# A hybrid RG-LRU and mLSTM block on eight cores: rows, keys and heads turned by DMA from the third tile on, first state product moved, merge items reordered

## The chip, the cores and the metric

One Trainium2 chip, all 8 of its cores. Each core runs the same program on 2 of the 16 sequences and exchanges nothing with the others. The metric is the device time of the slowest core in microseconds (us), as the median of several runs. The profile shows one execution, taken on the slowest core.

## The reference, cut to what matters

```python
xn = rms_norm(x, g_pre)                          # (16, 2048, 1024)
proj = einsum("bsd,de->bse", xn, w_in)           # r_x r_z m_x m_z m_o m_i m_f gate_r gate_m
u = causal_dwconv(r_x, rg_conv_w, rg_conv_b)
h_r = rg_lru(u, headwise(u, rg_w_a) + rg_b_a, headwise(u, rg_w_x) + rg_b_x, rg_lambda)   # scan over time
y_r = h_r * silu(r_z)
c = silu(causal_dwconv(m_x, ml_conv_w, ml_conv_b))
q, k, v = headwise(c, ml_w_q), headwise(c, ml_w_k) / sqrt(256), headwise(m_x, ml_w_v)    # 4 heads of 256
# per chunk of 128 steps: num = (q k^T * w) v + e * q C ;  C = decay * C + sum(wg * k v^T)
h_m = sigmoid(m_o) * mlstm_chunkwise(q, k, v, i_pre, logf)
h_m = (layer_norm(h_m per head) * ml_norm_g + ml_skip * c) * silu(m_z)
y = sigmoid(gate_r) * (y_r @ w_branch_r) + sigmoid(gate_m) * (h_m @ w_branch_m)
out = x + rms_norm(y @ w_out, g_post)
```

## The kernel before, in words

The 4096 rows of a core are 8 tiles `t` of 512 rows (four tiles are one sequence). Activations stand channels on partitions, rows along the free axis. One pass of the main loop, a head step `P` = 4t+h, does head h of tile t: two 128-channel pieces of the RG-LRU path and one mLSTM head, in four chunks (`sub`) of 128 rows. The 32 head steps are written out by hand, once for each engine, in one order per engine; semaphores alone tie the engines together. TensorE runs ahead through six PSUM banks that it fills in turn (`NROT`), and each fill waits until the bank's last content, six fills back, has been read.

The next tile's work and the last tile's end are woven in. Each head step has 11 places, `gap(P, 0)` to `gap(P, 10)`. Through h = 0, 1, 2 they hold the 32 merge items of tile t-1 (gates `gr`, `gm` on the normed rows; branches `br`, `bm` on the two mixers' outputs yrT and ymT), one item of eight 128x512 matmuls a place. In h = 3 they hold its eight output halves `("o", t-1, sub, hf)`, from place 2 on. `GAPS_MERGE` and `GAPS_OUT` are those tables. After the last head step the last tile's merge and output stand alone.

Three things are turned (transposed) on TensorE against an identity, eight 128x128 blocks at a time into a PSUM bank:
- **rows** (`x_rows`, L343): ScalarE scales 128 input rows to bf16 (`x_scale`, into the one buffer xs), TensorE turns them, VectorE multiplies by g_pre on the way to xnT (`x_turn`, L936).
- **keys** (`keys`, L420): the conv output cbf of the head step is turned, ScalarE copies it to cb (L779). `step_a` uses it in the state product (L468), written to the banks 6 and 7, which VectorE adds into the state Cst (`state`, L1064), which ScalarE scales to Cbf (`state_read`, L796) for the next chunk's numerator.
- **heads** (`heads_back`, L428): ScalarE normalises the four chunks of the last head (`heads_scale`, L753), TensorE turns them, VectorE makes ymT from them (`heads_out`, L1103 and L1113).

In a chunk `step_a` forms the scores (L459), VectorE masks them to smT (L1047), and `step_b` forms the numerators from smT and from Cbf (L479, L483), which VectorE multiplies by the output gate and takes statistics of (L1071 to L1076). Weights stream through two rings of eight 256 KB slots (`ringH`, `ringG`), filled by DMAs that SyncE issues (`feed_h`, `feed_g`) when the slot's last use is done. SyncE also issues the input and output rows. GpSimd makes casts (cbf, ubf), small powers and the sum yT.

## Time and profile before

| | |
|---|---|
| median of 3 runs | 1539.37 us (1538.21 to 1541.38) |
| the profiled execution | 1538.17 us; span of its slowest core 1536.4 us, other cores 1530.2 to 1535.3 us |
| TensorE busy | 1434.8 us (93% of the span), 8192 matmuls |
| VectorE, ScalarE, GpSimd busy | 997.8, 1019.1 and 412.0 us |
| DMA | 243.60 MB, mean 159 GB/s |

Read it so: an engine's busy time says how much work it has, not whether it is waited for. The rows of a stretch of time show that. A matmul's recorded duration overlaps the next one's, so what a group of matmuls costs TensorE is the distance from its start to the start of what follows. The first two tiles also bring in and cast the weights; from the third on each tile takes about 182 us.

### The profile page before, as it was taken

How to read it: one execution, taken by the hardware profiler on the slowest of the kernel's cores; microseconds unless marked ns; L12 is line 12 of the kernel's file. 1: busy time of each engine (PE TensorE's matmuls, PEld its weight loads, DVE VectorE, ACT ScalarE, POOL GpSimd, SP SyncE). 2: the span in 40 equal slices, each digit the busy share in tenths (PEclk: the TensorE clock that was granted, in tenths of full speed). 3: DMA queues.
4: the chain of work that ended last, by engine and by line, in shares of the span. 5: the costliest groups of instructions: out<-in, count | busy, mean ns of one | idle time of the engine just before them, and what ended most of it. 6: DMA issues, size and time to landing. Idle time of an engine off the chain costs nothing.

```text
span 1536.4 us, 24786 instructions; the slowest of 8 cores (1530.2 to 1536.4 us)
## 1 busy us (share of the span) xinstructions
PE 1434.8 (93%) x8192; PEld 761.4 (50%) x8192; DVE 997.8 (65%) x1851; ACT 1019.1 (66%) x1687; POOL 412.0 (27%) x765
## 2 busy tenths in 40 slices
...
GB/s 185 202 174 133 115 244 236 182 183 166 220 141 133 124 198 152 131 152 90 240 151 105 171 114 216 144 131 124 182 182 131 138 111 192 117 131 164 103 207 130
DMA packets 119502, 243.60 MB, mean 159 GB/s; under 512 B 13264, under 2 KB 13776, under 8 KB 119376
## 3 DMA queue, kind: packets, MB, share of 16 engines
...
## 4 chain that ended last, share of the span: by engine, by line
PE 71%; DVE 10%; ACT 8%; POOL 5%; issue 4%; DMA 2%; DVEq 0%; POOLq 0%; SPq 0%; ACTq 0%
PE ps L335 22%; PE ps L490 13%; PE ps L504 13%; PE ps L449 6%; PE ps L514 4%; DVE s_u L1000 3%; PE ps L391 2%; PE ps L468 1%; POOL s_cbf L1353 1%; PE ps L483 1%; POOL s_rs L1373 1%; ACT s_sqj L816 1%; PE ps L412 1%; PE ps L356 1%; ACT s_hn L753 1%
## 5 line engine op out<-in xcount | busy, mean ns | idle before, releaser
L335 PE MATMUL ps<-s_xnT,s_ringH 128*128 128x512 bf16 x2048 | 473.2, 379 | 1.3 <-DVE s_to_ L1071 1.3
L335 PEld LDWEIGHTS ps<-s_xnT,s_ringH 128*128 128x128 bf16 x2048 | 198.1, 98 | 221.2 <-DVE s_to_ L1071 3.9
L490 PE MATMUL ps<-s_xnT,s_ringG 128*128 128x512 bf16 x1024 | 243.3, 381 | 12.1 <-DVE s_xnT L936 10.0
L1381 POOL TENSOR_TENSOR s_yT<-s_ty 128x512 bf16<-128x512 f32 x64 | 83.8, 1309 | 339.7 <-DVE s_ty L1125 339.7
L808 ACT ACTIVATE s_trm<-ps 128x512 f32<-128x512 f32 x128 | 76.7, 599 | 134.5 <-PE ps L490 134.5
L490 PEld LDWEIGHTS ps<-s_xnT,s_ringG 128*128 128x128 bf16 x1024 | 98.8, 98 | 120.8 <-DVE s_xnT L936 11.0
L1000 DVE SCALAR_TENSOR_TENSOR s_u<-s_rxf,s_pv,s_u 128x512 f32<-128x512 f32 x192 | 147.8, 770 | 4.5
L1347 POOL CAST s_ubf<-s_u 128x512 bf16<-128x512 f32 x64 | 39.4, 616 | 347.4 <-DVE s_u L1000 347.4
L740 ACT ACTIVATE s_szm<-ps 128x512 f32<-128x512 f32 x64 | 38.2, 597 | 137.2 <-PE ps L335 137.2
L449 PE MATMUL ps<-s_ringH,s_xnT 128*128 128x256 bf16 x1024 | 125.5, 277 | 0.0
L514 PE MATMUL ps<-s_ringG,s_yT 128*128 128x512 bf16 x512 | 118.9, 382 | 4.1 <-DVE s_ty L1144 2.6
L504 PE MATMUL ps<-s_ymT,s_ringG 128*128 128x512 bf16 x512 | 121.1, 379 | 0.2 <-DVE s_ymT L1113 0.2
L504 PE MATMUL ps<-s_yrT,s_ringG 128*128 128x512 bf16 x512 | 121.3, 380 | 0.0
L449 PEld LDWEIGHTS ps<-s_ringH,s_xnT 128*128 128x128 bf16 x1024 | 101.1, 99 | 14.1 <-issue 0.3
L1064 DVE SCALAR_TENSOR_TENSOR s_Cst<-s_Cst,s_gcol,ps 128x514 f32<-128x514 f32 x112 | 83.2, 743 | 25.1 <-ACT s_Cbf L796 24.7
L1125 DVE SCALAR_TENSOR_TENSOR s_ty<-s_trm,ps 128x512 f32<-128x512 f32 x64 | 44.0, 687 | 84.8 <-PE ps L504 84.7
L1123 DVE SCALAR_TENSOR_TENSOR s_ty<-s_trm,ps 128x512 f32<-128x512 f32 x64 | 44.0, 687 | 82.7 <-PE ps L504 75.6
L796 ACT ACTIVATE s_Cbf<-s_Cst,s_gcol 128x514 bf16<-128x514 f32 x120 | 87.1, 726 | 1.7 <-DVE s_Cst L1059 1.4
L735 ACT ACTIVATE ps<-ps 128x512 f32<-128x512 f32 x64 | 37.3, 582 | 73.2 <-PE ps L335 72.9
L1071 DVE SCALAR_TENSOR_TENSOR s_to_<-s_to_,ps 128x257 f32<-128x257 f32 x128 | 53.5, 418 | 49.6 <-PE ps L483 43.3
L514 PEld LDWEIGHTS ps<-s_ringG,s_yT 128*128 128x128 bf16 x512 | 49.8, 98 | 59.2 <-DVE s_ty L1144 3.0
L504 PEld LDWEIGHTS ps<-s_ymT,s_ringG 128*128 128x128 bf16 x512 | 49.8, 98 | 56.5 <-DVE s_ymT L1113 0.8
...
## 6 DMA issues: line engine op xcount, KB each, us to landing
s_ringH<-wbf SPq DMA_DIRECT2D x280, 256.0 KB, 2.8
s_ringG<-wbf SPq DMA_DIRECT2D x280, 256.0 KB, 2.8
s_xt<-x SPq DMA_DIRECT2D x64, 512.0 KB, 5.7
out<-s_xt SPq DMA_DIRECT2D x32, 512.0 KB, 3.6
s_ringH<-wbig POOLq DMA_DIRECT2D x40, 256.0 KB, 6.3
wbf<-s_ringH SPq DMA_DIRECT2D x40, 256.0 KB, 5.9
s_ringG<-wbig POOLq DMA_DIRECT2D x40, 256.0 KB, 8.9
wbf<-s_ringG SPq DMA_DIRECT2D x40, 256.0 KB, 8.5
```

Of the source, the lines that this page charges most:

```text
L335: i = E.do(e.matmul(bank(b), ringH[:, s, k, :], xnT[:, tb, k, :], start=k == 0, stop=k == KC - 1))
L449: i = E.do(e.matmul(bank(b)[:, s2 * 256:(s2 + 1) * 256].rearrange("p (a c) -> p a c", a=2), xnT[:, tb, k, t0:t0 + 128], ringH[:, s:s + 2, ...
L490: i = E.do(e.matmul(bank(b), ringG[:, s, k, :], xnT[:, it[1] % 3, k, :], start=k == 0, stop=k == KC - 1))
L504: i = E.do(e.matmul(bank(b), ringG[:, s, k, :], y[:, t % 2, k, :], start=k == 0, stop=k == KC - 1))
L514: i = E.do(e.matmul(bank(b).rearrange("p (a c) -> p a c", a=4), yT[:, k, sub * 128:(sub + 1) * 128], ringG[:, s - 3:s + 1, k, :], start=k ...
L796: E.do(e.activation(Cbf[:, sub % 2, :, 0:257], Cst[:, h, :, 0:257], AF.Copy, scale=gcol[:, t % 2, 32 + sub * 4 + h:33 + sub * 4 + h])).the ...
L808: E.do(e.activation(trm[:, g, :], bank(b), AF.Tanh, scale=0.5)).then_inc(emptied[b], 1)
L1000: E.do(e.scalar_tensor_tensor(u32[:, p2, :], rxf[:, p2, jj:jj + T], pv[:, PV_RCW + jj, c:c + 1], u32[:, p2, :], ALU.mult, ALU.add)).then_i ...
L1064: E.do(e.scalar_tensor_tensor(Cst[:, h, :, 0:257], Cst[:, h, :, 0:257], gcol[:, t % 2, 32 + sub * 4 + h:33 + sub * 4 + h], dc, ALU.mult, A ...
L1071: E.do(e.scalar_tensor_tensor(to_[:, sub, 0:257], to_[:, sub, 0:257], 1.0, bank(b)[:, 128:385], ALU.add, ALU.mult)).then_inc(emptied[b], 1)
L1123: E.do(e.scalar_tensor_tensor(t1m, trm[:, 0, :], 1.0, bank(b), ALU.add, ALU.mult)).then_inc(emptied[b], 1)
L1381: E.do(e.tensor_tensor(yT[:, j, :], t1m, y2, ALU.add)).then_inc(sem("y_up"), 1)
```

## The change

From tile 2 on (`TURN` = 8, so P >= 8) the three turns are made by DMAs of 128x1024 bf16 that SyncE issues (`rows_turn`, `keys_turn`, `heads_turn`), each with a semaphore of its own (x_turned, c_turned, h_turned). Only the last head step's heads are still turned by TensorE. With that:
- rows: the DMA writes the turned rows straight into xnT, and VectorE multiplies them by g_pre in place (L981 of the new file). xs is free again when the DMA has landed.
- keys: the DMA writes cb, whose layout is now [2, NSUB, 128] for each partition. ScalarE's copy is gone for P >= 8.
- heads: the DMA writes a new buffer hT; VectorE reads it there. ScalarE's `heads_scale` moves behind values, queries and the first state read; VectorE's `heads_out` moves from the start of the head step to behind the first chunk's statistics and state update.

Apart from the turns:
- the state product becomes a function `outer`. For P >= 4 the first chunk's stands behind the first chunk's numerators (`step_b`) and no longer ahead of place 2; VectorE's `state(P, 0)` moves with it.
- the merge items of a tile stand in a new order: gr0 br0 gm0, then gr(j+1) bm(j) br(j+1) gm(j+1).
- the last output half stands at place 10 instead of 9, behind the next head's convolution (`m_conv`), and VectorE takes its part of it after `r_conv(Q, 1)`, which for these steps stands ahead of `heads_shift`.
- some row loads are issued sooner; the squares of the output use xs as their scratch buffer.

```diff
-GAPS_OUT = (2, 3, 5, 6, 7, 8, 9, 9)
+GAPS_OUT = (2, 3, 5, 6, 7, 8, 9, 10)
+def merge_order(t):
+    order = [("gr", t, 0), ("br", t, 0), ("gm", t, 0)]
+    for j in range(7):
+        order += [("gr", t, j + 1), ("bm", t, j), ("br", t, j + 1), ("gm", t, j + 1)]
+    return order + [("bm", t, 7)]
...
+    def rows_by_dma(t):
+        return 4 * t >= TURN
+    def keys_by_dma(P):
+        return P >= TURN
+    def heads_by_dma(P):
+        return TURN <= P < NP - 1
...
+        def outer(P, sub):
             if not closes(P, sub):
-                for key in (("ct", P), ("v", P, sub // 2)):
-                    vb, vn = table.of[key]
+                vb, vn = table.of[("v", P, sub // 2)]
+                E.wait_ge(emptied[vb], vn)
+                if keys_by_dma(P):
+                    E.wait_ge(sem("c_turned"), 16 * (P - TURN + 1))
...
             gap(P, 2)
             step_b(P, 0)
+            if P >= 4:
+                outer(P, 0)
             gap(P, 3)
             step_a(P, 1)
+            outer(P, 1)
```

In ScalarE's head step:

```diff
             if P > 0:
-                heads_scale(P - 1)
+                if not heads_by_dma(P - 1):
+                    heads_scale(P - 1)
                 values(P)
...
             state_read(P, 0)
+            if heads_by_dma(P - 1):
+                heads_scale(P - 1)
             gap(P, 0)
```

In VectorE's:

```diff
             step_b(P, 0)
+            if P >= 4:
+                state(P, 0)
+            if heads_by_dma(P - 1):
+                heads_out(P - 1)
             gap(P, 3)
```

In SyncE's program:

```diff
+        def rows_turn(t, sub):
+            if t < NT and rows_by_dma(t):
+                E.wait_ge(sem("x_scaled"), 4 * t + sub + 1)
+                if t >= 3:
+                    look(E, ("gm", t - 3, 7))
+                E.do(e.dma_start_transpose(out=xnT[:, t % 3, :, sub * 128:(sub + 1) * 128], in_=xs[:])).then_inc(sem("x_turned"), 16)
+        def keys_turn(P):
+            E.wait_ge(sem("cbf_up"), 2 * P + 2)
+            look(E, ("pv", P - 1, 3))
+            E.do(e.dma_start_transpose(out=cb[:].rearrange("p k s c -> p (k s) c"), in_=cbf[:].rearrange("p k c -> p (k c)"))).then_inc(sem("c_turned"), 16)
+        def heads_turn(P):
+            E.wait_ge(sem("hn_up"), 4 * P + 4)
+            if P > TURN:
+                E.wait_ge(sem("h_read"), P - TURN)
+            E.do(e.dma_start_transpose(out=hT[:].rearrange("p s e c -> p (s e) c"), in_=hn[:].rearrange("p s c -> p (s c)"))).then_inc(sem("h_turned"), 16)
...
+            if keys_by_dma(P):
+                keys_turn(P)
             gap(P, 0)
...
             gap(P, 1)
+            if heads_by_dma(P - 1):
+                heads_turn(P - 1)
...
             gap(P, 5)
+            if h < 2:
+                rows_turn(t + 1, 2 * h)
...
             gap(P, 10)
+            if h < 2:
+                rows_turn(t + 1, 2 * h + 1)
```

The instructions of three engines at the start of head step 15 (h = 3 of tile 3), which stand for the other steps with turns by DMA. First TensorE before: s_mxb with s_wv is values, s_cbf with s_wM the queries, the two s_ident rows turn keys and heads, s_ubf the RG-LRU gates, s_qT with s_cbf the scores, s_wva with s_cb the state product, s_ringH with s_xnT the output gate, s_ringG with s_yT an output half, s_wva with s_smT and s_Cbf with s_qT the numerators.

```order
L401 MATMUL ps<-s_wv,s_mxb 128x256 x8
L412 MATMUL ps<-s_cbf,s_wM 128x512 x4
L420 MATMUL ps<-s_ident,s_cbf 128x128 x8
L428 MATMUL ps<-s_ident,s_hn 128x128 x8
L437 MATMUL ps<-s_ubf,s_wa 128x512
L439 MATMUL ps<-s_ubf,s_wx 128x512
L437 MATMUL ps<-s_ubf,s_wa 128x512
L439 MATMUL ps<-s_ubf,s_wx 128x512
L459 MATMUL ps<-s_qT,s_cbf 128x128 x2
L468 MATMUL ps<-s_wva,s_cb 128x257 x2
L449 MATMUL ps<-s_ringH,s_xnT 128x256 x16
L514 MATMUL ps<-s_ringG,s_yT 128x512 x8
```

And now:

```order
L422 MATMUL ps<-s_wv,s_mxb 128x256 x8
L433 MATMUL ps<-s_cbf,s_wM 128x512 x4
L462 MATMUL ps<-s_ubf,s_wa 128x512
L464 MATMUL ps<-s_ubf,s_wx 128x512
L462 MATMUL ps<-s_ubf,s_wa 128x512
L464 MATMUL ps<-s_ubf,s_wx 128x512
L484 MATMUL ps<-s_qT,s_cbf 128x128 x2
L474 MATMUL ps<-s_ringH,s_xnT 128x256 x16
L545 MATMUL ps<-s_ringG,s_yT 128x512 x8
L510 MATMUL ps<-s_wva,s_smT 128x257
L514 MATMUL ps<-s_Cbf,s_qT 128x257 x2
L499 MATMUL ps<-s_wva,s_cb 128x257 x2
```

Both rows that turn are gone, and the first state product went from behind the scores to behind the numerators.

ScalarE before, from the same place (s_hn is heads_scale, s_wva values, s_qT queries, s_cb the key copy, s_Cbf the state read, s_tr and s_ti the RG-LRU gates, s_to the output gate):

```order
L753 ACTIVATE s_hn<-s_to_,s_nmr,s_rs 128x256 x4
L764 ACTIVATE s_wva<-ps,s_gcol 128x256 x4
L773 ACTIVATE s_qT<-ps 128x512 x2
L779 ACTIVATE s_cb<-ps 128x1024
L796 ACTIVATE s_Cbf<-s_Cst,s_gcol 128x2x257
L713 ACTIVATE s_tr<-ps,s_hba 128x512
L717 ACTIVATE s_ti<-ps,s_hbx 128x512
L713 ACTIVATE s_tr<-ps,s_hba 128x512
L717 ACTIVATE s_ti<-ps,s_hbx 128x512
L785 ACTIVATE s_to_<-ps 128x2x256
```

And now:

```order
L805 ACTIVATE s_wva<-ps,s_gcol 128x256 x4
L814 ACTIVATE s_qT<-ps 128x512 x2
L839 ACTIVATE s_Cbf<-s_Cst,s_gcol 128x2x257
L794 ACTIVATE s_hn<-s_to_,s_nmr,s_rs 128x256 x4
L751 ACTIVATE s_tr<-ps,s_hba 128x512
L755 ACTIVATE s_ti<-ps,s_hbx 128x512
L751 ACTIVATE s_tr<-ps,s_hba 128x512
L755 ACTIVATE s_ti<-ps,s_hbx 128x512
L828 ACTIVATE s_to_<-ps 128x2x256
```

The key copy is gone, and heads_scale stands fourth and no longer first, still ahead of the RG-LRU gates.

VectorE before, from the same place (s_c from ps and then s_ymT are heads_out, s_u from s_ti is the RG-LRU input, s_smT the masked scores, s_Cst the state, s_gl a scan of the next tile's gates, which only h = 3 has, s_to to s_mv the first chunk's numerators and statistics):

```order
L1103 SCALAR_TENSOR_TENSOR s_c<-ps,s_pv,s_c 128x512 x2
L1113 TENSOR_TENSOR s_ymT<-s_c,s_szm 128x512 x2
L1006 SCALAR_TENSOR_TENSOR s_u<-s_ti,s_u 128x512
L1047 TENSOR_TENSOR s_smT<-ps,s_maskT 128x128
L1064 SCALAR_TENSOR_TENSOR s_Cst<-s_Cst,s_gcol,ps 128x2x257
L1006 SCALAR_TENSOR_TENSOR s_u<-s_ti,s_u 128x512
L963 SCALAR_TENSOR_TENSOR s_gl<-s_gA,s_Gext 4x512
L1071 SCALAR_TENSOR_TENSOR s_to_<-s_to_,ps 128x257
L1073 BN_STATS s_stats<-s_to_ 128x6
L1076 BN_AGGR s_mv<-s_stats 128x2
L1047 TENSOR_TENSOR s_smT<-ps,s_maskT 128x128
```

And now:

```order
L1055 SCALAR_TENSOR_TENSOR s_u<-s_ti,s_u 128x512
L1096 TENSOR_TENSOR s_smT<-ps,s_maskT 128x128
L1055 SCALAR_TENSOR_TENSOR s_u<-s_ti,s_u 128x512
L1012 SCALAR_TENSOR_TENSOR s_gl<-s_gA,s_Gext 4x512
L1120 SCALAR_TENSOR_TENSOR s_to_<-s_to_,ps 128x257
L1122 BN_STATS s_stats<-s_to_ 128x6
L1125 BN_AGGR s_mv<-s_stats 128x2
L1113 SCALAR_TENSOR_TENSOR s_Cst<-s_Cst,s_gcol,ps 128x2x257
L1157 SCALAR_TENSOR_TENSOR s_c<-s_hT,s_pv,s_c 128x512 x2
L1172 TENSOR_TENSOR s_ymT<-s_c,s_szm 128x512 x2
L1096 TENSOR_TENSOR s_smT<-ps,s_maskT 128x128
```

heads_out and the state update went from ahead of the first numerators to behind them, and now stand between these and the masking of the second chunk's scores.

## Rows read from the trace of the kernel before

**Rows 1.** The page: busy time of each engine over the span.

```profile
PE 1434.8 (93%) x8192; PEld 761.4 (50%) x8192; DVE 997.8 (65%) x1851; ACT 1019.1 (66%) x1687; POOL 412.0 (27%) x765
```

**Rows 2.** One tile's stretch: busy us (instructions), granted clock, DMA share, GB/s.

```profile
600.00:782.50 182.50, 177.17 (x1027) 94.42 (x1025) 124.66 (x232) 127.38 (x212) 44.98 (x84) 1.00 0.53 153
```

**Rows 3.** TensorE in order of time, one tile: start us, us, group [idle before].

```profile
652.03 1.90 PE L490 MATMUL ps<-s_xnT,s_ringG 128*128 128x512 bf16 x8 [1.66 <-DVE s_xnT L936]
...
697.37 0.39 PE L439 MATMUL ps<-s_ubf,s_wx 128*128 128x512 bf16 x1 [0.22 <-ACT s_wva L764]
698.16 0.38 PE L437 MATMUL ps<-s_ubf,s_wa 128*128 128x512 bf16 x1 [0.40 <-POOL s_ubf L1347]
...
699.26 0.28 PE L459 MATMUL ps<-s_qT,s_cbf 128*128 128x128 bf16 x2 [0.51 <-ACT s_cb L779]
...
740.21 1.02 PE L412 MATMUL ps<-s_cbf,s_wM 128*128 128x512 bf16 x4 [1.87 <-POOL s_cbf L1353]
```

**Rows 4.** TensorE in order of time, around one turn of keys.

```profile
604.83 0.61 PE L420 MATMUL ps<-s_ident,s_cbf 128*128 128x128 bf16 x8
605.28 1.89 PE L504 MATMUL ps<-s_ymT,s_ringG 128*128 128x512 bf16 x8
607.01 0.61 PE L428 MATMUL ps<-s_ident,s_hn 128*128 128x128 bf16 x8
```

**Rows 5.** ScalarE in order of time, start of head step 15.

```profile
693.80 2.07 ACT L753 ACTIVATE s_hn<-s_to_,s_nmr,s_rs 128x256 bf16<-128x256 f32 x4 [0.58 <-DVE s_nmr L1095]
695.78 1.54 ACT L764 ACTIVATE s_wva<-ps,s_gcol 128x256 bf16<-128x256 f32 x4
697.20 1.09 ACT L773 ACTIVATE s_qT<-ps 128x512 bf16<-128x512 f32 x2
698.16 1.05 ACT L779 ACTIVATE s_cb<-ps 128x1024 bf16<-128x1024 bf16 x1
699.06 0.76 ACT L796 ACTIVATE s_Cbf<-s_Cst,s_gcol 128x514 bf16<-128x514 f32 x1
699.68 0.71 ACT L713 ACTIVATE s_tr<-ps,s_hba 128x512 f32<-128x512 f32 x1
```

**Rows 6.** TensorE in order of time, head step 15 up to its second numerators.

```profile
694.14 1.04 PE L401 MATMUL ps<-s_wv,s_mxb 128*128 128x256 bf16 x8
...
703.10 0.27 PE L479 MATMUL ps<-s_wva,s_smT 128*128 128x257 bf16 x1
...
705.49 1.91 PE L449 MATMUL ps<-s_ringH,s_xnT 128*128 128x256 bf16 x16
707.23 0.27 PE L479 MATMUL ps<-s_wva,s_smT 128*128 128x257 bf16 x1
```

**Rows 7.** VectorE in order of time, head step 15.

```profile
701.99 0.28 DVE L1047 TENSOR_TENSOR s_smT<-ps,s_maskT 128x128 bf16<-128x128 f32 x1
702.19 0.74 DVE L1064 SCALAR_TENSOR_TENSOR s_Cst<-s_Cst,s_gcol,ps 128x514 f32<-128x514 f32 x1
...
703.45 1.27 DVE L963 TENSOR_TENSOR_SCAN s_gl<-s_gA,s_Gext 4x512 f32<-4x512 f32 x1
704.65 0.39 DVE L1071 SCALAR_TENSOR_TENSOR s_to_<-s_to_,ps 128x257 f32<-128x257 f32 x1
...
705.70 0.26 DVE L1047 TENSOR_TENSOR s_smT<-ps,s_maskT 128x128 bf16<-128x128 f32 x1
```

**Rows 8.** Groups of VectorE by line: busy, mean ns | idle before, released by.

```profile
L1103 DVE SCALAR_TENSOR_TENSOR s_c<-ps,s_pv,s_c 128x512 f32<-128x512 bf16 x64 | 45.0, 745 | 41.2 <-PE ps L428 37.0 <-POOL s_c L1358 4.2
L1113 DVE TENSOR_TENSOR s_ymT<-s_c,s_szm 128x512 bf16<-128x512 f32 x64 | 44.9, 742 | 0.0
```

**Rows 9.** DMA issues: KB each, median us to landing.

```profile
s_ringH<-wbf SPq DMA_DIRECT2D x280, 256.0 KB, 2.8
...
s_xt<-x SPq DMA_DIRECT2D x64, 512.0 KB, 5.7
...
s_ringG<-wbig POOLq DMA_DIRECT2D x40, 256.0 KB, 8.9
```

More of the change, by code:

```diff
@@ L620, in _ @@
             x_next(P, 10)
-        for j in range(8):
-            for k in ("gr", "br", "gm", "bm"):
-                if j == 0 and k == "br":
-                    heads_back(NP - 1)
-                item((k, NT - 1, j))
+        for i, it in enumerate(merge_order(NT - 1)):
+            if i == 1:
+                heads_back(NP - 1)
+            item(it)
         for sub in range(NSUB):
@@ L899, in _ @@
             gap(P, 10)
-        item(("gr", NT - 1, 0))
-        heads_scale(NP - 1)
-        for j in range(8):
-            if j > 0:
-                item(("gr", NT - 1, j))
-            item(("gm", NT - 1, j))
+        for i, it in enumerate(merge_order(NT - 1)):
+            if i == 1:
+                heads_scale(NP - 1)
+            item(it)
         for sub in range(NSUB):
@@ L1172, in _ @@
             gap(P, 0)
-            if P > 0:
+            if P > 0 and not heads_by_dma(P - 1):
                 heads_out(P - 1)
-            if t == 0 and h in (1, 2):
-                x_turn(1, 2 * h - 1)
+            if more and h in (1, 2):
+                x_turn(t + 1, 2 * h - 1)
             gap(P, 1)
@@ L1202, in _ @@
             gap(P, 6)
-            if more and t > 0 and h < 2:
-                x_turn(t + 1, 2 * h)
             step_a(P, 2)
@@ L1218, in _ @@
             gap(P, 8)
-            if t == 0 and h < 2:
-                x_turn(1, 2 * h)
+            if more and h < 2:
+                x_turn(t + 1, 2 * h)
             if outs:
```

110 lines of the change are left out of this document (73 added, 37 removed).

## The prediction, written before the changed kernel was run

> **What bounds the kernel now.** I read the page first, then one tile by its stretch of time, then TensorE's idle places in that tile, and last the three engines at the start of a head step. The page says that TensorE is busy for 93% of the span and no other engine for more than 66% [rows 1]. In a tile past the start it is 177.2 of 182.5 us, at the full clock, with the DMA engines at about half [rows 2]. So each instruction that leaves TensorE is worth its own length, as long as TensorE doesn't wait for others instead. The idle places of one tile are few and come back in every tile at the same instructions [rows 3]: 1.66 us before the first merge item of h = 1, three of together 1.13 us at the start of h = 3, and 1.87 us before the queries of the next tile.
>
> **What leaves TensorE.** Eight turns take from 604.83 to 605.28, 0.45 us [rows 4]. By DMA are then 24 groups of rows (six tiles of four), 24 of keys (P = 8 to 31) and 23 of heads (P = 8 to 30). 71 x 0.445 = **-31.6 us**.
>
> **What stalls go.**
> - The 1.66 us is a bank that VectorE empties late: the merge item's bank, six fills back, holds the turned rows, which VectorE reaches only behind `r_conv` [rows 3]. With rows by DMA that bank is gone. Six tiles (t = 1 to 6): **-10.0**.
> - The 1.87 us: the queries wait for GpSimd's cast of cbf [rows 3], which starts behind the convolution and the powers of the output. One output half of eight matmuls, 1.73 us (605.28 to 607.01 [rows 4]), now stands between convolution and queries, and its powers stand behind the cast. Six times, taken as gone: **-11.2**.
> - At the start of h = 3 TensorE waits for ScalarE's values, for GpSimd's ubf and for ScalarE's key copy [rows 3]. For P = 11 to 27 the key copy is gone and `r_conv(Q, 1)` is earlier: 5 x 1.13 = **-5.7**. What takes their place is counted next.
>
> Together -58.5.
>
> **What waits come.** I set the new order on a clock that starts where TensorE starts values, with the distances of the rows. ScalarE starts values at 0.75. It takes 1.42 for values (695.78 to 697.20), 0.96 for queries, 0.62 for the state read and 1.98 for heads_scale, and about 0.57 for each gate after it [rows 5]. The 0.90 of the key copy (698.16 to 699.06) is gone, but heads_scale has moved from ahead of TensorE's values to behind them, and so ScalarE reaches the first RG-LRU gate at 5.7, or at 6.2 behind a merge gate. Before it did so at 699.68 - 694.14 = 5.5 [rows 5, 6]. TensorE meanwhile comes 0.9 us sooner.
>
> - h = 0 to 2: TensorE: values 0.87, queries 0.87, merge item 1.73, gates 0.44, item 1.73, gates 0.44 = 6.1. The scores' bank is the one of the merge gate (ScalarE done 6.4): 0.3 wait. The output gate's bank is that of the first RG-LRU gate (done 6.95): 0.5 wait. 0.8 x 17 head steps = **+13.6**.
> - h = 3 has no merge items at places 0 and 1, so TensorE is there at 2.6. The scores wait for the queries' copy, until 3.3 (0.7). The first output half wants the bank of the first RG-LRU gate at 5.15, which ScalarE empties at about 6.45 (1.3). The numerators follow at 8.2. VectorE, masked by the gates, has done its two inputs at 8.85 and the scan for the next tile at 10.05 (1.20). Statistics take 1.05 (704.65 to 705.70), the state 0.7 [rows 7]: 11.75. The second state product wants the banks 6 and 7 at 10.6, gets them at 11.8 (1.2), and heads_out, four instructions of 0.74 that follow each other at about 0.66 [rows 8], ends at 14.4, the second mask at 14.7. TensorE wants that mask at 13.75, after 1.74 of output gate (705.49 to 707.23 [rows 6]): 0.95 more. Sum 4.2; second numerators at 14.7, before at 707.23 - 694.14 = 13.1 [rows 6]. Five head steps: **+21.0**. P = 31 has no scan: **+2.9**.
> - The moved state product alone: in h = 1, 2 a branch item ahead of the statistics makes the state end at 12.9, TensorE wants the banks at 12.8: 0.2 x 12. In P = 5 to 7 about 0.4 each. **+3.6**. Its cover is place 3 (1.73 us); without an item there the whole 1.8 us of statistics and state would show.
>
> Together +41.1, so 58.5 - 41.1 = **-17.4 us**.
>
> **The DMAs themselves.** No row shows a turn by DMA. The bounds: no quicker than a plain copy of the same 256 KB from SyncE, 2.8 us to landing; at the other end the slowest kind of that size, 8.9 [rows 9]. It cuts its data finer than a plain copy, so I take the row of the transfer twice as large, 5.7. What it may take before TensorE sees it:
> - heads: issued at 5.9 in h = 3 (heads_scale ends at 5.8), wanted by VectorE at 11.75: 5.9 us. In h = 2, 1, 0 the issue is behind place 1 at 6.2, and with VectorE's slack ahead of the second mask the budgets are 6.5, 7.1 and 7.3.
> - rows: the odd ones, issued behind place 10, may take about 7; the even ones are issued behind place 5 and read behind place 8, with more room.
> - keys: about 8, with the product moved; TensorE is their only reader.
>
> At 5.7 all fit, barely. At 2.8 nothing more is won, since VectorE comes no sooner. Beyond, each us costs 1 us in each of 6, 12, 18 and at last 23 head steps. At 8.9: 3.0 x 6 + 2.4 x 6 + 1.8 x 6 + 1.6 x 5 = 51 us. Break-even is at about 7.4.
>
> SyncE issues in order, and behind each turn are weight loads. They cover themselves: a slot is refilled a ring of eight uses ahead, and DMAs are busy for 0.53 [rows 2]. Twelve turns a tile at the 5.7 us of the row would at most add 68 us of 182 to it if each filled all engines. If that cover were gone TensorE would wait on ringG or ringH, which no row of one tile shows.
>
> Of turns by DMA the Trainium skill speaks twice. "Advanced Engine Details and Errata", section X-Bar Transpose (TRN2), has them as fast as regular DMAs: 2.8 us here, and the sum stays -17.4. No run here shows it yet. "VectorE: DVE Perf Modes", section on the three transpose paths, gives 1309 ns for one 128x128 block by DMA against 390 ns on TensorE; this trace has 0.056 us a block for TensorE in a row of eight (0.45 / 8 [rows 4]), so its figures are of single blocks. If eight blocks took eight times its DMA figure, an estimate by that page, a turn would take 10.5 us, and the time would be near 1610.
>
> **Sum.** The profiled execution took 1538.2 us (span 1536.4), so it would take 1520.8. The median of the runs is 1.2 above it: **1522 us**.
>
> **The rivals.**
> - **A. As summed**, turns land within about 7 us: 1510 to 1535. 45%.
> - **B. The turns land late** (this ends slower). Place: VectorE stands at heads_out, and behind it in its queue is the mask that TensorE's second numerators need. Decides from 7.4 us on; at 8.9 us it gives 1522 + 51 = 1573. For it: a finer-cut transfer on the same rings as weight loads that were just issued; 8.9 and 5.7 stand in the rows. Against: DMA at half load. 24%. Beside it, the page "VectorE: DVE Perf Modes" of the Trainium skill (same section as above) would have a turn take 10.5 us, by the estimate given there.
> - **C. The waits I charge don't come in full**, because ScalarE and VectorE catch up where my clock has them in a fixed chain. With half of the 41: 1522 - 20 = 1502. For it: both engines are busy for only two thirds. 14%.
> - **D. It moves the bound but not the time**: the long VectorE chain of h = 3 (statistics, state, heads_out, mask) costs in every head step about what it costs in h = 3. One us more in 17 head steps gives 1522 + 17 = 1539. For it: margins of 0.1 to 0.9 us in h = 0 to 2 on my clock. 17%, half of it within 0.2% (3 us, about what a measurement of this kernel can tell).
>
> Faster: A, C and a part of D (0.04): 0.63. Same 0.09. Slower: B and the rest of D: 0.28. Range 1498 to 1573: it holds A, D, most of C and the part of B up to the row of 8.9.
>
> **What would show it.** TensorE: the turns' matmuls fall from 768 to 200; no wait of L521 for VectorE in h = 1; no wait of the queries for GpSimd at a tile's start; in h = 3 waits for ScalarE's gate, for s_Cst and for s_smT that sum to about 4 us. DMA issues: the turns' us to landing, below 6. VectorE's idle time before reading s_hT near nothing. If that idle is several us in each head step, B holds. I am wrong too if SyncE itself is held by issuing a turn and weight loads come late, or if TensorE's clock falls behind a wait of over 2 us.

## The result, and the profile after

| | before | after |
|---|---|---|
| median | 1539.29 us (1537.50 to 1625.08, 21 runs) | 1544.12 us (1536.79 to 1742.84, 21 runs) |
| ratio of the runs, 95% interval | | 1.0028 [1.0015, 1.004] |
| spans of the eight cores, mean over the runs (before: those beside the first experiments) | 1533.6 us, slowest 3.0 above | 1531.0 us, slowest 10.4 above |

The change makes the kernel slower by 0.28%, where 1522 us and faster had been forecast. The third row of the table already says that there are two results in one. The mean core is 2.6 us faster. The slowest of the eight, which is the metric, stands 10.4 us above the mean instead of 3.0. (The medians, here and below, are over all runs; ratios, means and scatter leave out the runs in which a whole die ran at a lower clock, and without these the medians are up to 1.7 us lower.)

The profiled execution took 1539.6 us. The page of its slowest core, core 5, where before it was [rows 1]:

```profile
PE 1416.0 (92%) x7624; PEld 728.9 (47%) x7624; DVE 1000.6 (65%) x1851; ACT 996.9 (65%) x1663; POOL 421.7 (27%) x765
```

568 matmuls are gone, as forecast, and TensorE's busy share fell: it waits more. One tile's stretch, as in [rows 2]:

```profile
600.00:782.50 182.50, 175.58 (x943) 89.91 (x941) 126.29 (x235) 125.94 (x211) 47.76 (x82) 1.00 0.61 171
```

TensorE, start of head step 15 (the place of [rows 6]):

```profile
706.38 0.28 PE L484 MATMUL ps<-s_qT,s_cbf 128*128 128x128 bf16 x2 [0.21 <-ACT s_qT L814]
...
709.62 1.89 PE L545 MATMUL ps<-s_ringG,s_yT 128*128 128x512 bf16 x8 [1.20 <-ACT s_tr L751]
...
715.05 0.39 PE L499 MATMUL ps<-s_wva,s_cb 128*128 128x257 bf16 x2 [1.16 <-DVE s_Cst L1113]
...
717.78 0.28 PE L510 MATMUL ps<-s_wva,s_smT 128*128 128x257 bf16 x1 [0.59 <-DVE s_smT L1096]
```

These are the four waits that the prediction named for h = 3, at the instructions that it named, 3.2 us where it had 4.2. A head step of h = 0 (P = 12) has one of 0.29 for the output gate:

```profile
665.12 1.92 PE L474 MATMUL ps<-s_ringH,s_xnT 128*128 128x256 bf16 x16 [0.29 <-ACT s_tr L751]
```

VectorE in head step 15 (where [rows 7] stand before): state, heads_out, and only then the second mask.

```profile
714.25 0.75 DVE L1113 SCALAR_TENSOR_TENSOR s_Cst<-s_Cst,s_gcol,ps 128x514 f32<-128x514 f32 x1
714.91 1.41 DVE L1157 SCALAR_TENSOR_TENSOR s_c<-s_hT,s_pv,s_c 128x512 f32<-128x512 bf16 x2
716.24 1.29 DVE L1172 TENSOR_TENSOR s_ymT<-s_c,s_szm 128x512 bf16<-128x512 f32 x2
717.44 0.28 DVE L1096 TENSOR_TENSOR s_smT<-ps,s_maskT 128x128 bf16<-128x128 f32 x1
```

The turns mostly land in time. The group of heads_out's readers of hT (busy us, mean ns | idle before, released by; [rows 8] before), and a weight load's median landing time (KB each, us; [rows 9] before):

```profile
L1157 DVE SCALAR_TENSOR_TENSOR s_c<-s_hT,s_pv,s_c 128x512 f32<-128x512 bf16 x46 | 32.4, 746 | 7.0 <-DMA s_hT<-s_hn 7.0
```

```profile
s_ringH<-wbf SPq DMA_DIRECT2D x280, 256.0 KB, 3.0
```

VectorE waited for hT 7.0 us in the whole span, over 23 head steps. The median landing times of the turns on core 5 were 3.7 us for rows, 4.3 for keys and 3.6 for heads. I had taken 5.7. A median says nothing of the few that are late, and these are what counts below.

**What differs between cores.** TensorE's waits on core 5 (span 1537.7 us) and on core 7 (1514.7 us) of the same execution: us in total, times, longest.

```profile
PE ps L510 <- DVE s_smT L1096: 15.7, 12, 5.9
PE ps L499 <- DVE s_Cst L1113: 8.1, 17, 1.2
PE ps L545 <- ACT s_tr L751: 6.6, 6, 1.2
PE ps L499 <- DMA s_cb<-s_cbf: 5.9, 2, 3.3
PE ps L521 <- DMA s_ringG<-wbf: 4.9, 6, 1.2
```

```profile
PE ps L510 <- DVE s_smT L1096: 10.6, 12, 2.8
PE ps L499 <- DVE s_Cst L1113: 8.1, 17, 1.2
PE ps L545 <- ACT s_tr L751: 6.5, 6, 1.2
```

The waits made by the new order (s_Cst, s_tr) are the same on both. Core 5 has in addition one of 5.9 for a mask, two for keys by DMA, and weights. The 5.9 belongs to the very first row turn, in the second tile, while the G weights are cast and stored. SyncE's queue on core 5 (start, us, the turn's instruction), then VectorE and TensorE behind it:

```profile
214.41 7.08 SPq L1605 DMA_TRANSPOSE s_xnT<-s_xs  x1
```

```profile
234.22 1.23 DVE L981 TENSOR_TENSOR s_xnT<-s_xnT,s_pv 128x1024 bf16<-128x1024 bf16 x1 [8.25 <-DMA s_xnT<-s_xs]
```

```profile
237.49 0.40 PE L510 MATMUL ps<-s_wva,s_smT 128*128 128x257 bf16 x1 [5.89 <-DVE s_smT L1096]
```

The same on core 7:

```profile
210.98 1.66 SPq L1605 DMA_TRANSPOSE s_xnT<-s_xs  x1
```

```profile
226.83 1.22 DVE L981 TENSOR_TENSOR s_xnT<-s_xnT,s_pv 128x1024 bf16<-128x1024 bf16 x1 [3.19 <-DMA s_xnT<-s_xs]
```

The stretch from 232 to 245 us on core 5, then on core 7 (TensorE busy first; the last three are granted clock, DMA share, GB/s):

```profile
232.00:245.00 13.00, 7.51 (x26) 3.20 (x27) 9.38 (x19) 5.97 (x9) 3.83 (x9) 0.74 0.85 280
```

```profile
232.00:245.00 13.00, 12.65 (x76) 6.18 (x74) 9.51 (x18) 9.33 (x18) 7.74 (x14) 1.00 0.99 266
```

The turn landed within about 20 us on core 5 and 16 on core 7. VectorE stands at it, and behind it in its queue is the mask for TensorE. On core 5 the stretch with that wait also has a lower granted clock (0.74 on average, against 1.00 on core 7). Over the eight cores the issue of this one DMA took SyncE 7.6, 1.6, 5.8, 3.2, 2.9, 7.1, 10.3 and 1.7 us, for spans of 1533, 1525, 1533, 1525, 1527, 1538, 1535 and 1515: the four long ones are the four late cores.

**Where on its way a core loses.** The matmuls of values open each head step, so the distance between two of them is a step's length. Step 4, in which the first row turn is made, before (core 1), then in the change on core 5 and on core 7:

```profile
192.83 1.04 PE L401 MATMUL ps<-s_wv,s_mxb 128*128 128x256 bf16 x8
...
239.41 1.04 PE L401 MATMUL ps<-s_wv,s_mxb 128*128 128x256 bf16 x8
```

```profile
192.55 1.04 PE L422 MATMUL ps<-s_wv,s_mxb 128*128 128x256 bf16 x8
...
246.96 1.04 PE L422 MATMUL ps<-s_wv,s_mxb 128*128 128x256 bf16 x8
```

```profile
190.26 1.04 PE L422 MATMUL ps<-s_wv,s_mxb 128*128 128x256 bf16 x8
...
237.39 1.04 PE L422 MATMUL ps<-s_wv,s_mxb 128*128 128x256 bf16 x8
```

It took 46.6 us before, 54.4 on core 5 and 47.1 on core 7. A whole later tile, steps 20 to 23, took 181.9 us before (918.50 to 1100.37 on core 1) and takes 178.8 on core 7 (905.48 to 1084.30) and 179.3 on core 5 (925.16 to 1104.50): the change gains 2.5 to 3 us in it, on the slowest core too.

### The profile page after: what moved, and what is told of

Its sections match the earlier page's. It is cut to its first block, busy times and chain, and to the rows that moved or that the text cites. A ratio compares the mean times of both kernels' runs of the same rounds, so it can differ in the third digit from the quotient of the medians.

```text
span 1537.7 us, 23720 instructions; the slowest of 8 cores (1514.7 to 1537.7 us)
## 1 busy us (share of the span) xinstructions
PE 1416.0 (92%) x7624; PEld 728.9 (47%) x7624; DVE 1000.6 (65%) x1851; ACT 996.9 (65%) x1663; POOL 421.7 (27%) x765
## 2 busy tenths in 40 slices
DMA packets 194474, 262.16 MB, mean 170 GB/s; under 512 B 88240, under 2 KB 88752, under 8 KB 194352
## 4 chain that ended last, share of the span: by engine, by line
PE 60%; DVE 12%; ACT 8%; DMA 8%; issue 7%; POOL 3%; SPq 2%; DVEq 0%; POOLq 0%; ACTq 0%
PE ps L353 19%; PE ps L521 11%; PE ps L535 10%; PE ps L474 4%; PE ps L545 4%; PE ps L412 2%; ACT s_hn L794 2%; DMA s_hT<-s_hn 1%; PE ps L433 1%; DMA s_xnT<-s_xs 1%; DVE s_ti L1066 1%; DVE s_Cst L1113 1%; DMA s_cb<-s_cbf 1%; PE ps L499 1%; PE ps L422 1%
## 5 line engine op out<-in xcount | busy, mean ns | idle before, releaser
L1049 DVE SCALAR_TENSOR_TENSOR s_u<-s_rxf,s_pv,s_u 128x512 f32<-128x512 f32 x192 | 160.1, 834 | 4.5
L521 PEld LDWEIGHTS ps<-s_xnT,s_ringG 128*128 128x128 bf16 x1024 | 100.5, 99 | 119.7 <-issue 11.5
L839 ACT ACTIVATE s_Cbf<-s_Cst,s_gcol 128x514 bf16<-128x514 f32 x120 | 87.7, 731 | 16.1 <-DVE s_Cst L1113 12.2
L1055 DVE SCALAR_TENSOR_TENSOR s_u<-s_ti,s_u 128x512 f32<-128x512 f32 x64 | 47.4, 740 | 69.4 <-ACT s_ti L755 69.0
L1184 DVE SCALAR_TENSOR_TENSOR s_ty<-s_trm,ps 128x512 f32<-128x512 f32 x64 | 43.9, 686 | 56.6 <-PE ps L535 56.3
L545 PEld LDWEIGHTS ps<-s_ringG,s_yT 128*128 128x128 bf16 x512 | 49.4, 98 | 65.3 <-issue 10.2
L1120 DVE SCALAR_TENSOR_TENSOR s_to_<-s_to_,ps 128x257 f32<-128x257 f32 x128 | 53.3, 417 | 37.2 <-PE ps L514 31.6
```

Of the source, the lines that this page charges most:

```text
L521: i = E.do(e.matmul(bank(b), ringG[:, s, k, :], xnT[:, it[1] % 3, k, :], start=k == 0, stop=k == KC - 1))
L545: i = E.do(e.matmul(bank(b).rearrange("p (a c) -> p a c", a=4), yT[:, k, sub * 128:(sub + 1) * 128], ringG[:, s - 3:s + 1, k, :], start=k ...
L839: E.do(e.activation(Cbf[:, sub % 2, :, 0:257], Cst[:, h, :, 0:257], AF.Copy, scale=gcol[:, t % 2, 32 + sub * 4 + h:33 + sub * 4 + h])).the ...
L1049: E.do(e.scalar_tensor_tensor(u32[:, p2, :], rxf[:, p2, jj:jj + T], pv[:, PV_RCW + jj, c:c + 1], u32[:, p2, :], ALU.mult, ALU.add)).then_i ...
L1055: E.do(e.scalar_tensor_tensor(u32[:, p2, :], ti[:, p2, :], 1.0, u32[:, p2, :], ALU.add, ALU.mult)).then_inc(sem("rg_u2"), 1)
L1120: E.do(e.scalar_tensor_tensor(to_[:, sub, 0:257], to_[:, sub, 0:257], 1.0, bank(b)[:, 128:385], ALU.add, ALU.mult)).then_inc(emptied[b], 1)
```

## The experiments

"Mean" is the mean of the eight spans over a kernel's runs, "above" how far the slowest core stands over it. Each experiment has 4 to 13 runs. The kernel before, in the same runs, had a mean of 1533.6 to 1534.1 and 2.5 to 3.3 above.

| kernel | median us | ratio to before | mean | above |
|---|---|---|---|---|
| after | 1544.1 | 1.0028 [1.0015, 1.004] | 1531.0 | 10.4 |
| e1_order_only | 1546.2 | 1.005 [1.0038, 1.0063] | 1540.6 | 3.4 |
| e2_rows_only | 1536.0 | 0.9981 [0.9972, 0.9989] | 1528.0 | 5.3 |
| e3_keys_only | 1537.3 | 0.999 [0.9981, 0.9999] | 1531.1 | 3.8 |
| e4_heads_only | 1558.4 | 1.013 [1.0117, 1.0143] | 1552.4 | 4.1 |
| e5_rows_keys | 1532.7 | 0.9953 [0.9941, 0.9965] | 1521.6 | 8.3 |
| e6_idle_heads | 1530.9 | 0.9943 [0.9928, 0.9958] | 1520.2 | 8.0 |
| e7_product_only | 1545.0 | 1.0031 [1.0019, 1.0043] | 1539.7 | 2.5 |
| e8_scale_first | 1551.0 | 1.0069 [1.0053, 1.0084] | 1537.8 | 10.1 |
| e9_rows_later | 1527.5 | 0.9918 [0.9905, 0.9932] | 1521.1 | 3.2 |
| e10_heads_behind_mask | 1539.0 | 0.9991 [0.998, 1.0002] | 1529.6 | 6.3 |
| e11_keys_product_back | 1558.9 | 1.0122 [1.0102, 1.0143] | 1547.8 | 9.2 |
| e12_rows_product_back | 1521.7 | 0.9888 [0.9874, 0.9901] | 1517.5 | 2.8 |
| e13_heads_later | 1538.9 | 1.0004 [0.998, 1.0028] | 1525.7 | 12.1 |
| e14_heads_product_back | 1547.0 | 1.0049 [1.0037, 1.0062] | 1541.4 | 3.5 |
| e15_rows_alone | 1521.3 | 0.9883 [0.9867, 0.9898] | 1517.8 | 1.7 |
| e16_all_rows_later | 1539.7 | 1.0006 [0.9996, 1.0015] | 1532.8 | 5.0 |

**One part at a time.** `TURN` is split into three, and 100 means never. Rows that TensorE turns stand at their places of before.

```diff
-TURN = 8
+TURN_R = 100    # e2: 8
+TURN_K = 100    # e3: 8
+TURN_H = 100    # e4: 8
```

> No turn by DMA at all: keys, heads and rows are turned on TensorE as before (rows at the places they had before), and the rest of the change stays (first state product behind the first numerators, the merge's order, the halves of the output). Theory 1 (turns land late, at random, on some core when they queue behind a burst of weight loads): without turns no core is late, so the time is that of before, 1539 us, give or take 6 for the moved products, and the eight spans lie within 8 us of each other as before. Theory 2 (the turns' traffic and SyncE's 1.2 us for each delay the weight loads): the same, 1539 give or take 6. Theory 3 (the reordering costs, the turns don't): it is at least as slow as the changed kernel's 1544 us, rather 1560 and more, since the 22 us that the turns save on TensorE are missing.

> Only the input rows are turned by DMA (24 turns, from the third tile's rows, which are turned while the second tile is computed); keys and heads go over TensorE. Theory 1: the first row turn stands among the G weights that are cast and stored for the first time and lands up to 20 us late on some cores; 24 x 0.445 = 10.7 us of TensorE and up to 10 us of waits for the x bank are gained, 5 to 20 lost on the slowest core, so 1530 to 1545 us, with core spans apart by 10 us or more and the excess in the second tile. Theory 2: with a third of the turns a third of the delay, about 1538 to 1542, with the delay at the weight loads. Theory 3: as the order alone.

> Only the keys are turned by DMA (24 turns). Theory 1: at the first head of each tile the turn is issued behind SyncE's burst of held loads and lands late (3.3 us waited by the first state product on core 5 of the changed kernel, 6 such places); 10.7 us of TensorE and part of the 11.2 us of waits for the cast keys are gained: 1525 to 1538 us. Theory 2: a third of the delay of the weight loads, 1535 to 1540. Theory 3: as the order alone.

> Only the heads are turned by DMA (23 turns, none of them near a burst). Theory 1: they land in 3.6 to 4 us on every core, inside their 5.9 to 7.3 us; 23 x 0.445 = 10.2 us gained and nothing lost: 1529 us give or take 5, and the eight spans within 8 us. Theory 2: a third of the traffic and issue time, so a third of the delay: about 1537. Theory 3: as the order alone.

The order alone costs 7 us, so theories 1 and 2 missed it by 1 us, and theory 3 is right only in that it costs something: the time is not 1560. On top of it rows gain 10.2, keys 8.8, and the heads, which both had expected to gain, cost 12.2. TensorE's waits of e4_heads_only, then of e1_order_only:

```profile
PE ps L512 <- DVE s_smT L1105: 9.8, 11, 2.8
PE ps L501 <- DVE s_Cst L1122: 8.0, 17, 1.2
PE ps L547 <- ACT s_tr L755: 7.2, 6, 1.3
PE ps L486 <- ACT s_trm L855: 5.8, 11, 0.6
PE ps L476 <- ACT s_tr L755: 4.4, 15, 0.3
```

```profile
PE ps L501 <- DVE s_Cst L1122: 5.2, 17, 0.5
PE ps L512 <- DVE s_smT L1105: 5.0, 4, 2.8
PE ps L486 <- ACT s_cb L826: 3.3, 7, 0.5
PE ps L464 <- POOL s_ubf L1421: 3.2, 7, 0.9
```

With the heads by DMA TensorE waits for ScalarE's gates in 15 head steps at the output gate and in 6 at the first output half, and for a mask 11 times instead of 4. None of these rows is a DMA; the waits for G weights, which are not shown, are 7.4 us in e4 and 3.4 in e1. In e3_keys_only the wait for the key copy (3.3) shrinks to 0.7, but that for GpSimd's ubf, one instruction ahead of it, grows from 3.2:

```profile
PE ps L464 <- POOL s_ubf L1421: 7.2, 7, 1.3
```

In the change itself, and in e4_heads_only, that wait is down to 0.3 us, since `r_conv(Q, 1)` stands earlier there. It does so only where the heads are turned by DMA, so in e3 it stands where it stood before.

**Heads out, and heads' DMAs without their moves.** e5_rows_keys has TURN_H = 100. e6_idle_heads adds to it:

```diff
-            if heads_by_dma(P - 1):
+            if 8 <= P - 1 < NP - 1:
                 heads_turn(P - 1)        # SyncE; nobody reads hT
```

> Rows and keys are turned by DMA, heads on TensorE with heads_scale, heads_out and the convolution at their places of before. The four singles gave 1546.2 for the order alone, rows -10.2, keys -8.9, heads +12.2. Theory 4 (what costs is the move of the heads, not late turns): the parts add up, 1546.2 - 10.2 - 8.9 = 1527 us, and heads then cost 17 on top. Theory 1 (turns land late at random on some core): two kinds of turns scatter the cores, the slowest sets the time, and it stays at 1533 to 1538.

> As e5_rows_keys, and SyncE also issues the 23 turns of the heads into hT, which nobody reads: TensorE still turns them. It has the traffic, the small packets and SyncE's time of the heads' turns and none of their moves. Theory 4 (the moves cost): within 2 us of e5_rows_keys. Theory 2 (traffic and issue time delay the weight loads, or the other turns): 10 us and more above it, about 1540.

Without the heads' turn the time is 1532.7, 11.5 below the change. The 23 idle turns cost nothing (1530.9). So it is not the traffic, the small packets or SyncE's time, but the moves and what waits for hT. It isn't the 1527 of theory 4's sum of parts, and theory 1, with 1533 to 1538, came nearer: the mean fell by 19.0 (alone rows 12.6 and keys 9.5), but the slowest core, 3.4 above the mean in e1, is 8.3 above it. The first row turn in SyncE's queue of e5_rows_keys, core 3 (span 1514.0), then core 6 (1532.6):

```profile
213.39 2.39 SPq L1618 DMA_TRANSPOSE s_xnT<-s_xs  x1
```

```profile
212.79 10.00 SPq L1618 DMA_TRANSPOSE s_xnT<-s_xs  x1
```

**Which move of the order costs, and which of the heads.** e7_product_only has no turn by DMA and the old tables. e8_scale_first is the change with heads_scale in front of values.

```diff
-    order = [("gr", t, 0), ("br", t, 0), ("gm", t, 0)]
...
+    return [(k, t, j) for j in range(8) for k in ("gr", "br", "gm", "bm")]
```

```diff
-                if not heads_by_dma(P - 1):
-                    heads_scale(P - 1)
+                heads_scale(P - 1)
                 values(P)
```

> No turn by DMA, the merge items and the output halves in the order of before; of the reordering only the first state product behind the first numerators is left (and some row loads sooner). Of the 7.3 us that the order alone costs, my sum had 3.6 for this product. If the product is the cost: 1543 to 1546 us. If the merge's order or the last output half is: 1539 to 1541.

> The changed kernel (all turns by DMA) with ScalarE's heads_scale back in front of values. Theory 4a (what costs is that heads_scale's 2 us stand between TensorE's values and the RG-LRU gates, 23 times, since ScalarE did them before in time that it had to wait anyway): the waits for the gates' banks go (0.8 x 17 and most of the 2.5 in h = 3, 5 times, so up to 25 us), 1520 to 1528. Theory 4b (what costs is VectorE's heads_out and state behind the first numerators, ahead of the second mask): it stays within 4 us of the changed kernel's 1544, or above it, since values come later.

The moved product alone costs 5.3 us (1545.0 against 1539.7). heads_scale first makes it worse by 7: theory 4a falls in this form. TensorE then waits for ScalarE's values, 6.8 us at one line.

**Rows later, heads_out later, product back.** e9 and e12 have TURN_R = 12, and so has e11. e10_heads_behind_mask:

```diff
-            if heads_by_dma(P - 1):
-                heads_out(P - 1)
             gap(P, 3)
             step_a(P, 1)
...
             state(P, 1)
+            if heads_by_dma(P - 1):
+                heads_out(P - 1)
```

e11 and e12 (TURN_K = 8 and 100), on TensorE and alike for `state` on VectorE:

```diff
-            if P < 4:
-                outer(P, 0)
+            outer(P, 0)
...
-            if P >= 4:
-                outer(P, 0)
```

> As e5_rows_keys, but rows are turned by DMA only from the fourth tile (the third tile's rows go over TensorE). On the eight cores of the changed kernel and of e5_rows_keys SyncE needs between 1.6 and 10.6 us to issue the first row turn alone, which stands in the second tile among the casts and stores of the G weights, and cores on which it is long end late. Theory 5 (this one place makes most of the scatter): the mean of the eight spans rises by 2 to 4 us (four turns and one x bank back on TensorE) and the slowest core comes down towards it, from 8 us above the mean to about 5; the time is 1528 to 1532. If the scatter comes from the keys' turns at each tile's start: it stays 8 above the mean, 1533 to 1536.

> The changed kernel with VectorE's heads_out moved behind the second mask and the second state update. Theory 4b (heads_out's 2.7 us ahead of the second mask are what the heads' turn by DMA costs): the waits for smT, s_Cst and trm after the first chunk shrink, 8 us and more are regained, below 1536. If it costs by something else (ScalarE's later gates, hT landing late): within 3 us of 1544.

> As e9_rows_later, with the first state product and its state update back at the place of before (ahead of place 2). The product alone cost 5.3 us without turns (e7_product_only). But the key turn now has about 3.5 us less to land. If turns land in 4.5 us as in the median and that is soon enough: about 5 below e9_rows_later, 1525. If the product was moved because the keys by DMA come too late for the old place: equal or slower, with waits of TensorE for s_cb by DMA in most head steps.

> Only the rows by DMA, from the fourth tile on, with the product at the place of before: next to the kernel before it has 20 row turns less on TensorE (8.9 us) and five x banks less (8.3 us), and the merge items in the new order (about 1). Summed on the time of before: 1539.3 - 17 + 1 = 1523 us with no scatter; by the measured gain of rows over the order alone (mean of the spans -12.6 for six tiles, so -10.5 for five), 1529 to 1531.

e9: I had expected the mean to rise, but it stays (-0.5), and the slowest core comes down from 8.3 to 3.2 above it. The one place in the second tile had made the scatter, and cost 5 us. e10 regains 5.1 in the median, less than theory 4b wanted, and only 1.4 in the mean, which is within the runs' noise; the rest is less scatter. So it doesn't show that heads_out ahead of the mask is what costs (the head steps below say more). e11: with the product back the keys by DMA come too late.

```profile
PE ps L501 <- DMA s_cb<-s_cbf: 35.9, 11, 7.2
```

So keys by DMA need the moved product. That doesn't pay: e9_rows_later, which has both on top of e12, is 5.8 us slower than e12 (3.6 in the mean). e12, rows alone with the product back, is the fastest so far: 17.9 below before.

**The rest of the heads' cost, and the rows alone.** e13_heads_later adds to e10:

```diff
-            if heads_by_dma(P - 1):
-                heads_scale(P - 1)
             gap(P, 0)
             rg_tanh(P, 0)
             gap(P, 1)
             rg_tanh(P, 1)
+            if heads_by_dma(P - 1):
+                heads_scale(P - 1)
```

e14_heads_product_back is e4 with the product back. e15_rows_alone is e12 with the old tables. e16_all_rows_later is the change with TURN_R = 12.

> As e10_heads_behind_mask, and ScalarE's heads_scale stands behind the RG-LRU gates instead of ahead of them (SyncE's turn of the heads one place later). In e10_heads_behind_mask TensorE still waits for ScalarE's gates: 6.6 us (6 times) at the first output half and 3.2 us (11) at the output gate. Theory 4c (the rest of the heads' cost is heads_scale ahead of the gates): these waits go, 8 to 12 us, to 1527 to 1531. If they are merely passed on, to the output gate behind heads_scale and from there to VectorE's first product: 1537 to 1541.

> As e4_heads_only (1558.4 us), with the first state product and its state update back at the place of before. Both the state update and heads_out stand between the first numerators and the second mask on VectorE in e4_heads_only. If the two moves only add: 1558.4 - 5.3 = 1553 us. If they get in each other's way (one chain on VectorE): 8 us and more come back, 1550 or less, and TensorE's waits for s_Cst and s_smT behind the first chunk (8.0 and 9.8 us) fall by more than half.

> The kernel before and the rows by DMA from the fourth tile, nothing else (merge items, output halves and state product as before): e12_rows_product_back (1521.7 us) without the merge's new order and the later output half. By e7_product_only and e1_order_only these two cost 1 us: 1521 us, give or take 2. If the new order is what lets the rows pay, above 1525.

> The changed kernel with rows by DMA only from the fourth tile; keys and heads as in the change. In the changed kernel the slowest core is 10.4 us above the mean of the eight, in e5_rows_keys 8.2, and with the rows later (e9_rows_later) 3.2. If the first row turn is what scatters the changed kernel too: the mean stays at 1531 give or take 1, the slowest is 3 to 5 above it, and the time is 1535 to 1538. If the turns of keys and heads scatter it: 1541 to 1545.

e13: the waits for the gates went, and branch items now wait for heads_out's ymT instead (in e4 2.2 us, five times):

```profile
PE ps L537 <- DVE s_ymT L1181: 11.9, 9, 3.3
```

The mean fell by 3.9, the slowest core rose to 12.1 above it, and the median is that of e10. e14: 11.4 come back where adding would give 5.3, so the two moves, the product's and the heads', do get in each other's way. That VectorE is where they meet is argued, not shown: TensorE's waits for s_Cst shrank from 8.0 to 0.6 us, but those for the mask, which should have shrunk too, rose from 9.8 to 15.9. e15 equals e12, so the gain is the rows' alone. The new merge order did remove the queries' wait for cbf, and other waits took its place: in one tile of e12, then in the same tile of e15:

```profile
685.70 1.90 PE L355 MATMUL ps<-s_xnT,s_ringH 128*128 128x512 bf16 x8 [0.68 <-DVE s_to_ L1126]
...
735.18 1.89 PE L523 MATMUL ps<-s_xnT,s_ringG 128*128 128x512 bf16 x8 [0.44 <-DMA s_ringG<-wbf]
```

```profile
734.67 1.02 PE L432 MATMUL ps<-s_cbf,s_wM 128*128 128x512 bf16 x4 [1.86 <-POOL s_cbf L1417]
```

e16: in the change itself, too, the first row turn makes over half of the scatter (10.4 to 5.0 above the mean, the time -4.4). The mean rose by 1.8 (expected: within 1), so the time ended above what I gave. Its core 2 still waits 10.2 us for keys by DMA, five times, core 0 6.1.

**Head step by head step.** Lengths in us, in one execution of each kernel. Steps 4, 8 and 20 are given as the least and the most of the eight cores; in steps 21 to 23 the cores agree within 0.06 us, so one number stands for all. The last column is the sum of the six steps of h = 0 from step 8 to 28, mean of the cores.

| kernel | 4 (h = 0) | 8 (h = 0) | 20 (h = 0) | 21 | 22 | 23 (h = 3) | h = 0, six |
|---|---|---|---|---|---|---|---|
| before | 46.6 to 47.6 | 47.1 | 47.1 | 45.14 | 46.25 | 43.35 | 281.1 |
| e7_product_only | 47.0 | 47.4 | 47.4 | 45.60 | 46.45 | 43.24 | 282.7 |
| e1_order_only | 47.0 | 46.3 to 49.3 | 46.3 | 45.86 | 47.40 | 43.25 | 276.6 |
| e3_keys_only | 47.0 | 50.6 to 51.9 | 46.4 to 49.6 | 45.05 | 46.10 | 42.77 | 283.7 |
| e4_heads_only | 47.0 | 46.3 to 47.3 | 46.3 to 47.0 | 46.26 | 46.36 | 45.26 | 279.2 |
| e9_rows_later | 47.0 | 49.7 to 52.4 | 45.0 to 46.0 | 44.60 | 45.12 | 42.76 | 278.4 |
| e12_rows_product_back | 46.6 | 44.9 to 46.5 | 44.9 to 45.0 | 44.80 | 45.24 | 43.42 | 270.7 |
| e15_rows_alone | 46.6 to 47.1 | 46.2 to 46.3 | 46.2 | 44.70 | 44.42 | 43.42 | 276.7 |
| after | 47.1 to 57.5 | 45.8 to 49.7 | 44.4 to 45.5 | 44.56 | 45.45 | 44.36 | 273.3 |
| e10_heads_behind_mask | 47.9 to 55.6 | 46.9 to 51.9 | 46.1 to 47.4 | 44.57 | 45.45 | 43.31 | 280.3 |
| e13_heads_later | 45.2 to 55.2 | 45.7 to 50.0 | 45.1 to 50.3 | 43.75 | 44.75 | 42.50 | 284.6 |

- Turns that come late cost almost only in the steps of h = 0: in step 4, the first row turn, and at each later tile's start. Keys by DMA lengthen step 8 by 4.5 us from e1 to e3 and, with the product, by 5.1 from e12 to e9 (means of the cores); on core 0 of e9 TensorE waits 4.6 us there for the turned keys. In e9 the keys and the moved product gain 1.0 us a tile in steps 21 to 23 against e12 and lose 7.7 in the six steps of h = 0.
- The merge order (e7 to e1) gives 1.05 us in step 20, where the queries' wait was, and takes 0.26 and 0.95 in steps 21 and 22.
- heads_out behind the mask (after to e10) gives 1.05 in step 23 and costs 1.2 in a step of h = 0 (280.3 against 273.3 for six): there TensorE waits for ymT (1.1 us on core 3 in step 28, which has no wait for it in the change).
- heads_scale behind the gates (e10 to e13) gives 0.7 to 0.8 us in each of the steps 21 to 23, on all cores, and loses 4.3 in the six of h = 0. There VectorE waits for hT and TensorE for ymT (3.1 and 3.7 us on core 5 in step 16). So e13 gains in most head steps, and its cores scatter in steps 4 and 20, where turns come late.

## Why the prediction was wrong

The forecast was -17.4 us and the change measured +4.8. The step that failed is the part on **the DMAs themselves**: "At 5.7 all fit, barely", so that late turns were charged nothing: one landing time for all turns, the DMA load of a steady tile, and a sum for one core. What the runs show in its place is by head step. In a quiet tile the forecast sum comes out. By the prediction's own terms steps 20 to 23 should drop 12 turns (5.34 us) and 4.66 of stalls (1.66, 1.87, 1.13) and take on 7.0 of waits (3 x 0.8, 4.2, 2 x 0.2), which makes -3.0; core 7 has -3.05. That core's whole span, 1514.7, is 18.9 below the mean of before. The other seven are 10 to 23 us behind it, in one and the same execution. They lose most of this in step 4 (50.6 to 57.5 us against 47.1) and in the steps of h = 0 that follow, first of all step 8 (48.6 to 49.7 against 45.8), where row and key turns come late. Starting the row turns one tile later gave back 4.4 us (e16).

That the quiet tile agrees is in part luck, since two misses cancel in it: the order costs 1.0 us there (e1 against before, steps 20 to 23) where -1.5 was forecast, and the heads cost less than forecast. The same sum by the parts of the change, against what each moved. "Mean" leaves out how far the slowest core stands above it, but late turns lengthen the mean too.

| part | terms of the prediction | forecast | measured, mean (median) |
|---|---|---|---|
| order without turns | +3.6 product, -11.2 queries' wait | -7.6 | +7.0 (+7.3), e1 |
| rows | -10.7, -10.0 | -20.7 | -12.6 (-10.2), e2 to e1 |
| keys | -10.7, -5.7 | -16.4 | -9.5 (-8.8), e3 to e1 |
| heads | -10.2, +37.5 | +27.3 | +9.4 (+11.5), after to e5 |
| slowest core over the mean | none | 0 | +7.4 |

Rows and keys together moved the mean by 19.0. So 1533.6 + 7.0 - 19.0 + 9.4 = 1531.0, the mean after, and with 7.4 for the slowest core the change is +4.8, which is the difference of the medians. Point by point:

- **"What leaves TensorE", -31.6: not contradicted.** 568 matmuls went, as forecast, and no row speaks against the 0.445 a turn.
- **"What stalls go": one of three paid.** The rows' x bank (-10.0) did: e15_rows_alone, five tiles of rows and nothing else, gained 18.1 (16.3 in the mean) where the terms give 20 x 0.445 + 5 x 1.66 = 17.2. The stall stands in h = 2, not in h = 1 as the prediction has it: step 22 is the one that e15 shortens most, by 1.83 us. The queries' wait (-11.2) went from the trace and nothing came of it: e12 and e15 differ in it by 11.4 us of waits (10.5 and 21.9 in total) and by 0.4 us in time. Of the h = 3 stalls (-5.7) the key copy's went; in e3 GpSimd's ubf ahead of it took 4.0 more, and in the change both are gone, so a part of this term belongs to the heads' line of the table. I had removed a wait without asking what TensorE would wait for next at that place.
- **The moved product, +3.6: too small.** 5.3 without turns. Step by step it costs 0.3, 0.46 and 0.2 us in steps 20, 21 and 22, where I had 0, 0.2 and 0.2.
- **"What waits come", +41.1: right places, too large.** One step of h = 3 has 3.2 of the 4.2, the step of h = 0 above 0.3 of the 0.8. The heads cost 9 to 12 us net instead of 27, so their waits came to about half. That is what rival C describes, and yet the time went the other way. This miss was in the change's favour, so it hid the ones before it.
- **The turn at 5.7 us: right side, wrong question.** Medians are 3.6 to 4.3, so in the steady tiles rival B is out. "The even ones ... with more room" failed at the first row turn, which stands in the second tile, where the DMAs are near full (0.85 and 0.99 above) and not at the 0.53 of [rows 2]. It landed within 16 us on core 7 and 20 on core 5. Rival B had late turns in every head step, at heads_out; they came in a few, at rows and keys.
- **Rival D** names 1539, the nearest number, but not for its reason: steps 21 and 22 did not grow by a chain like that of h = 3, they shrank by 0.6 and 0.8 us.
- **One core for eight.** The sum was made for the profiled core. A DMA that lands late at random adds to the slowest core each time, and +7.4 came of it. "SyncE itself is held by issuing a turn" was named as what would make me wrong and was given no chance or price.

On turns by DMA the Trainium skill has two sentences that bear on this ("Advanced Engine Details and Errata", section X-Bar Transpose (TRN2), and "VectorE: DVE Perf Modes", section on the three transpose paths). By the first a turn is as fast as a regular DMA; in the trace it is somewhat slower, 3.6 to 4.3 us against 3.0 of a weight load of the same size. The 10.5 us of my estimate by the second is seen nowhere in the medians.

What stays open: why the turn in step 4 holds SyncE 1.6 us on one core and 10.3 on another, what sets which cores are late at a tile's start, and how the rest of the heads' cost splits between ScalarE's later gates and VectorE's chain, since each move tried gains in other steps (e10 in h = 3, e13 in h = 1 to 3) and loses in h = 0.
